# A two-stage kernel on eight cores: the own stage rewritten, two conv blocks' taps and the LayerNorm moved into the stage after it

**Profiler page.** One profiled execution on the slowest core, in us unless ns is written; L12 is line 12 of the kernel. 1 busy time (PEld: TensorE's weight loads), 2 busy tenths in 40 slices (PEclk: granted clock), 3 DMA queues, 4 the chain that ended last, 5 costly groups with the idle time before them and its releaser, 6 DMA issues.

```text
span 1411.8 us, 68980 instructions; the slowest of 8 cores (1396.9 to 1411.8 us)
## 1 busy us (share of the span) xinstructions
PE 1231.7 (87%) x30970; PEld 1093.0 (77%) x30970; DVE 871.5 (62%) x1977; ACT 736.3 (52%) x1708; POOL 634.4 (45%) x916
## 2 busy tenths in 40 slices
PE   4587864389999999999999999999999999997898
PEld 4577853378888888888888888888888888986563
DVE  2599984535656656576666656676656656664543
ACT  3232324457565566666565666666565666544421
POOL 1255641365455453635455453636455454431211
PEclk9798877689999999999999999999999999997899
DMA  7411141511010110101010101101010111006001
GB/s 163 91 60 60 61 142 45 146 61 63 4 63 4 63 33 35 38 29 63 5 63 4 63 34 34 40 26 64 4 64 4 64 34 57 10 6 222 3 17 45
DMA packets 46741, 73.81 MB, mean 52 GB/s; under 512 B 28880, under 2 KB 29776, under 8 KB 44400
## 3 DMA queue, kind: packets, MB, share of 16 engines
q1 hardware_dynamic: 46448, 69.40, 15.7%
HBM read 64.15 MB, written 5.24 MB: 49 GB/s over the span
## 4 chain that ended last, share of the span: by engine, by line
PE 60%; DVE 8%; ACT 8%; issue 4%; SPq 1%; DMA 1%; POOL 1%; ACTq 0%; DVEq 0%; POOLq 0%
PE b_acc L1662 26%; PE b_bank L1766 5%; PE b_bank L1750 5%; PE b_bank L1781 5%; DVE b_X_V L1526 3%; PE b_bank L1828 2%; PE b_acc L1693 2%; ACT b_xT L937 2%; PE b_acc L1681 2%; PE b_bank L1852 2%; PE b_bank L1794 1%; PE b_bank L1866 1%; PE b_bank L1963 1%; PE b_bank L1885 1%; ACT b_k_mod L1027 1%
## 5 line engine op out<-in xcount | busy, mean ns | idle before, releaser
L1662 PE MATMUL b_acc<-b_x_hi,b_w_hi 128*128 128x256 f32 x1152 | 339.7, 295 | 42.6 <-POOL b_x_lo L1192 33.1
L1662 PE MATMUL b_acc<-b_x_lo,b_w_hi 128*128 128x256 f32 x1152 | 339.7, 295 | 0.0
L1662 PE MATMUL b_acc<-b_x_hi,b_w_lo 128*128 128x256 f32 x1152 | 339.3, 295 | 0.0
L1662 PEld LDWEIGHTS b_acc<-b_x_hi,b_w_hi 128*128 128x128 f32 x1152 | 221.2, 192 | 47.7 <-POOL b_x_lo L1192 33.3
L1662 PEld LDWEIGHTS b_acc<-b_x_lo,b_w_hi 128*128 128x128 f32 x1152 | 221.2, 192 | 5.3 <-issue 0.8
L1662 PEld LDWEIGHTS b_acc<-b_x_hi,b_w_lo 128*128 128x128 f32 x1152 | 221.2, 192 | 4.6
L944 ACT ACTIVATE b_keep<-b_raw,b_mu 128x256 f32<-128x256 f32 x144 | 73.2, 508 | 282.7 <-DVE b_raw L1338 281.6
L1178 POOL COPY b_carry<-b_raw 128x1 f32<-128x1 f32 x144 | 34.7, 241 | 291.4 <-ACT b_raw L945 289.5
L595 PE MATMUL a_pj<-a_x_hi,a_w_hi 128*128 128x272 f32 x320 | 102.8, 321 | 48.0 <-DVE a_raw L549 28.1
L1338 DVE TENSOR_TENSOR b_raw<-b_acc,b_rs 128x256 f32<-128x256 f32 x144 | 60.0, 418 | 123.4 <-PE b_acc L1662 115.9
L1246 POOL TENSOR_TENSOR b_k_mod<-b_k_mod,b_mix 128x512 f32<-128x512 f32 x32 | 40.8, 1274 | 172.7 <-DVE b_log_W L1503 169.5
(11 more groups left out here) (219 smaller groups left out, 2980.4 us busy)
## 6 DMA issues: line engine op xcount, KB each, us to landing
b_xT<-in_xT_seen SPq DMA_DIRECT2D x16, 1024.0 KB, 4.8
b_xT<-in_x_seen SPq DMA_DIRECT2D x16, 1024.0 KB, 5.1
a_w<-in_w_units SPq DMA_DIRECT2D x20, 512.0 KB, 3.7
b_ow<-in_w_out SPq DMA_DIRECT2D x4, 1024.0 KB, 12.6
b_mix<-in_w_prefix SPq DMA_DIRECT2D x5, 576.0 KB, 10.7
a_xT<-in_xT_own SPq DMA_DIRECT2D x4, 544.0 KB, 9.9
a_x<-in_x_own SPq DMA_DIRECT2D x1, 2048.0 KB, 15.2
own_mix<-a_mix SPq DMA_DIRECT2D x8, 256.0 KB, 2.4
```

The costliest lines, as they stand in the source:

```text
L1662: last = pe.matmul(pj[g % 2], w[:, kb, cs], x[:, m % 2, kb], start=kb == 0 and n == 0, stop=kb == KB - 1 and n == 2)
```

**Timings so far.**

- time, median of 3 runs: 1427.47 us (1427.19 to 1437.17)
- profiled execution: its own time, its span: 1413.62 us, 1411.8 us
- spans of the 8 cores: 1396.9 to 1411.8 us
- busy, whole span: PE 1231.7 us (87%), DVE 871.5 (62%), ACT 736.3 (52%), POOL 634.4 (45%)
- chain that ended last: PE 60%, DVE 8%, ACT 8%, issue 4%
- GpSimd's low part of a unit's weights (L458), 20 of them: 2620 ns each
- VectorE's copy of a projection out of PSUM (L548, L549), 40 of them: 427 ns each

**Task.**

```python
h = rmsnorm(x, pre_g)
p = h @ w_in                                   # 1024 -> 29 units of 128 columns
ps = token_shift(p[..., :N_SHIFT], mu_shift)   # p + (previous row - p) * mu
r, k, v, z_r, wd, ad = split(ps)
w_log = -softplus(-(w0 + tanh(wd) @ w_up)) - 0.5; decay = exp(-exp(w_log)); a = sigmoid(a0 + ad @ a_up)
kk = normalised(k * k_k); k = k * (1 + (a - 1) * k_a)
o = wkv7_scan(r, decay, k, v, kk, a)           # 8 heads x 64, delta rule, chunks of 64
y_rwkv = (group_norm(o) + bonus) * silu(z_r)
u, gt, z_c = split(p[..., N_SHIFT:])
c = causal_depthwise_conv(u * sigmoid(gt), dw_w, dw_b)   # 512 channels, 31 taps
y_conv = silu(layer_norm(c, ln_g, ln_b)) * silu(z_c)
out = x + rmsnorm(concat(y_rwkv, y_conv) @ w_out, post_g)
```

**Change tried.** The squares of x for the RMS scale are summed by TensorE from x transposed, and x is scaled before it is split, so that projections are used straight out of PSUM. In the own stage only conv blocks 0 and 1 get their taps, all 31 on VectorE, six to a unit. Blocks 2 and 3 get theirs in the state stage (three steps after each projection unit of the slots before 0, three steps a slot from then on), and the LayerNorm and gates follow in slots 12 to 24. The split of the nine prefix units' weights moves into the own stage (hi on ScalarE, lo on VectorE), the first block's x and its squares too are loaded there, and the small constants come packed in three transfers instead of some twenty. Buffers that the moved work holds longer share their place with tiles that the last slots use.

```diff
+OWN_TAP_BLOCKS = 2
...
+TAPS_A_UNIT = 6
...
+            def prefix(kb):
...
+                sp.dma_start(first.rooms[r], inp["w_prefix"][kb * P:(kb + 1) * P, :]).then_inc(p_loaded[r], 16)
...
+            load_shapes(sp, s_loaded)
             for q in range(X_PARTS):
                 kbs = slice(q * KB // X_PARTS, (q + 1) * KB // X_PARTS)
                 sp.dma_start(xt[:, kbs], inp["xT_own"][:, kbs]).then_inc(x_loaded[q], 16)
                 if q == 0:
-                    weights(0)
...
+                    sp.dma_start(first.fixed[:], inp["fixed_consts"]).then_inc(f_loaded, 16)
+            weights(0)
             weights(1)
-            with nc.allow_non_contiguous_dma("small constants"):
...
+            sp.dma_start(small[:], inp["own_consts"]).then_inc(c_loaded, 16)
+            for o in range(2, units):
                 weights(o)
-                done = o - 4
...
+                for kb in prefix_after(o, 2):
+                    prefix(kb)
+                if o == 6:
+                    sp.dma_start(first.xt[:], inp["xT_seen"][0]).then_inc(first.x_loaded, 16)
+                if o >= 4 and OWN_ORDER[o - 4] < SHIFT_UNITS:
+                    store(o - 4)
+            for o in range(units - 4, units - 1):
+                store(o)
+            sp.wait_ge(plo_ready, KB)
+            sp.dma_start(first.x0, inp["x_seen"][0:RB, :].rearrange("(j p) d -> p j d", p=P)).then_inc(first.n_loaded, 16)
+            store(units - 1)
...
+            def split_prefix(kb):
+                r = kb % len(first.rooms)
+                act.wait_ge(p_loaded[r], 16 * (kb // len(first.rooms) + 1))
+                act.activation(first.whi[:, kb], first.rooms[r], ACT.Copy, scale=first.gcol[:, kb:kb + 1]).then_inc(phi_ready, 1)
             for kb in range(KB):
                 act.wait_ge(x_loaded[kb * X_PARTS // KB], 16)
-                act.activation(xhi[:, kb], xt[:, kb], ACT.Copy, scale=gcol[:, kb:kb + 1]).then_inc(hi_ready, 1)
-                if kb == 0:
+                if kb >= 2:
+                    act.wait_ge(sq_used, kb - 1)
+                act.activation(x2[:, kb % 2], xt[:, kb], ACT.Square).then_inc(sq_ready, 1)
+            act.wait_ge(setup, 1)
+            act.wait_ge(sq_used, KB)
+            act.activation(rsb[:].rearrange("p (h t) -> p h t", h=2), pss[:, :, 0:HB], ACT.Sqrt, scale=1.0 / D, bias=eps[:]).then_inc(std_ready, 1)
+            for kb in range(KB):
+                act.wait_ge(xs_ready, kb + 1)
+                act.activation(xhi[:, kb], xt[:, kb], ACT.Copy).then_inc(hi_ready, 1)
+                if kb == 1:
                     split(0)
-            split(1)
...
+                if kb == 5:
+                    split(1)
             split(2)
...
-            def products():
...
-                    act.activation(keep[:, n % 2], raw[:, b, HALO:], ACT.Copy, scale=mq[:, u:u + 1])
-                    act.activation(past[:, n % 2], raw[:, b, HALO - 1:OT - 1], ACT.Copy, scale=mu[:, u:u + 1]).then_inc(keep_ready, 1)
-                if o + 3 < len(OWN_ORDER):
+                    act.activation(keep[:, n % 2], pj[:, b, :, 2:2 + OWN // 2], ACT.Copy, scale=mq[:, u:u + 1]).then_inc(keep_ready, 1)
+                if o + 3 < units:
                     split(o + 3)
-                for _ in range(products_after(o)):
...
+                for kb in prefix_after(o, 4):
+                    split_prefix(kb)
...
-            pool.wait_ge(setup, 2)
...
+            for o in range(3, units):
+                low(o)
...
+            v.memset(eps[:], RMS_EPS).then_inc(setup, 1)
+            v.wait_ge(std_ready, 1)
+            ch.link(v.reciprocal(rsb[:], rsb[:]))
+            v.wait_ge(f_loaded, 16)
             for kb in range(KB):
+                v.scalar_tensor_tensor(xt[:, kb], xt[:, kb], first.gcol[:, kb:kb + 1], rsb[:], MUL, MUL).then_inc(xs_ready, 1)
+            for kb in range(KB):
+                v.wait_ge(xs_ready, kb + 1)
                 v.wait_ge(hi_ready, kb + 1)
-                v.scalar_tensor_tensor(xlo[:, kb], xt[:, kb], gcol[:, kb:kb + 1], xhi[:, kb].bitcast(F32), MUL,
...
+                v.tensor_tensor(xlo[:, kb], xt[:, kb], xhi[:, kb].bitcast(F32), SUB).then_inc(lo_ready, 1)
+            v.wait_ge(c_loaded, 16)
+            v.tensor_scalar(wcv, wcv, 0.5, None, MUL)
+            v.tensor_scalar(first.taps, first.taps, 0.5, None, MUL)
+            ch.link(v.tensor_scalar(mq[:], mu, -1.0, 1.0, MUL, ADD))
+            v.sem_inc(setup, 1)
+            def low_prefix(kb):
+                v.wait_ge(phi_ready, kb + 1)
+                v.wait_ge(lo_ready, KB)
+                v.scalar_tensor_tensor(first.wlo[:, kb], first.rooms[kb % len(first.rooms)], first.gcol[:, kb:kb + 1],
...
-                for t in range(2, TAPS - SIDE_TAPS):
-                    o = a if t % 2 == 0 else odd[:]
+                for t in range(2, TAPS):
+                    to = a if t % 2 == 0 else odd[:]
                     ch.wait(marks[t % 2])
-                    marks[t % 2] = ch.mark(v.scalar_tensor_tensor(o, g[:, tap0 + t:tap0 + t + OWN], wcv[:, k, t:t + 1], o,
+                    marks[t % 2] = ch.mark(v.scalar_tensor_tensor(to, g[:, tap0 + t:tap0 + t + OWN], wcv[:, k, t:t + 1], to,
                                                                   MUL, ADD))
-                    if t % 6 == 0:
+                    if t % TAPS_A_UNIT == 0:
                         yield
                 ch.wait(max(marks))
-                ch.link(v.tensor_tensor(a, a, odd[:], ADD))
-                v.wait_ge(tap_used, added(k, SIDE_TAPS - 1))
-                v.tensor_tensor(a, a, side[:, k % 2], ADD).then_inc(conv_ready, 1)
+                v.tensor_tensor(a, a, odd[:], ADD).then_inc(conv_ready, 1)
...
             for o, u in enumerate(OWN_ORDER):
                 b = o % 2
-                v.wait_ge(pj_filled, o + 1)
...
                 if U_U <= u < U_U + NP:
                     k = u - U_U
-                    v.wait_ge(raw_ready, o + 1)
+                    v.wait_ge(pj_filled, o + 1)
                     v.wait_ge(gate_ready, k + 1)
-                    v.scalar_tensor_tensor(G[:, k], th[:, k % 2], 1.0, raw[:, b], ADD, MUL).then_inc(glu_ready, 1)
+                    v.scalar_tensor_tensor(glu_halves(k), th[:, k % 2], 1.0, pj[:, b, :, 0:HB], ADD, MUL).then_inc(glu_ready, 1)
                 if u >= U_ZC:
                     k = u - U_ZC
                     v.wait_ge(tz_ready, k + 1)
-                    v.scalar_tensor_tensor(sz[:, k], sz[:, k], 1.0, raw[:, b, HALO:], ADD, MUL).then_inc(sz_ready, 1)
+                    v.scalar_tensor_tensor(sz[:, k], sz[:, k], 1.0, pj[:, b, 0], ADD, MUL).then_inc(sz_ready, 1)
+                if u < SHIFT_UNITS:
...
+                    v.scalar_tensor_tensor(mix[:, n % 2], pj[:, b, :, 1:1 + OWN // 2], mu[:, u:u + 1], keep[:, n % 2], MUL,
+                                           ADD).then_inc(mixed, 1)
                 if o >= 1:
 
                     next(pieces, None)
-                if o == NORM_AFTER:
...
+                for kb in prefix_after(o, 5):
+                    low_prefix(kb)
...
+            for kb in range(KB):
+                pe.wait_ge(sq_ready, kb + 1)
                 for h in range(2):
-                    hs = slice(h * HB, (h + 1) * HB)
...
+                    last = pe.matmul(pss[:, h, 0:HB], cst("ones"), x2[:, kb % 2, h * HB:(h + 1) * HB], start=kb == 0, stop=kb == KB - 1)
+                last.then_inc(sq_used, 1)
+            for o in range(2):
+                pe.wait_ge(whi_ready, o + 1)
+                pe.wait_ge(wlo_ready, o + 1)
+                products(o, (0, 2), 0, 1)
+            for o in range(2):
+                products(o, (1,), 0, 1).then_inc(pj_filled, 1)
...
+CONV = 12
+TAPS_EARLY = 3
...
+            def conv_step(s):
+                if s == CONV + 1:
+                    ring.wait_filled(act, ("mean", s))
+                    ring.drained(act.activation(tmp[1], ring[("mean", s)][:], ACT.Copy, scale=1.0 / DC), ("mean", s))
+                    ring.wait_drained(act, ("mean", s))
+                    act.sem_inc(cmean_ready, 1)
...
+                if s == CONV + 9:
+                    act.wait_ge(cnorm_ready, NP)
+                    for p in range(NP):
+                        last = act.activation(conv[:, p], conv[:, p], ACT.Identity, scale=first.cols[:, 1, p:p + 1], bias=first.cols[:, 2, p:p + 1])
+                    ch.link(last)
+                    for p in range(3):
+                        act.activation(tmp[p], conv[:, p], ACT.Tanh, scale=0.5).then_inc(ctanh_ready, 1)
+                if s == CONV + 11:
+                    act.wait_ge(yc_ready, 1)
+                    act.activation(tmp[0], conv[:, 3], ACT.Tanh, scale=0.5).then_inc(ctanh_ready, 1)
...
             slot(first_slot)
-            for kb in range(KB):
-                act.wait_ge(w_loaded[kb], 16)
-                act.activation(whi[:, kb], wst[kb], ACT.Copy, scale=gcol[:, kb:kb + 1]).then_inc(whi_ready, 1)
+            squares(0)
...
```

(140 more changed lines are left out.)

366 lines of the change are left out of this document (123 added, 243 removed).

**Forecast.** The prediction took VectorE, loaded by the conv taps, to bound the own stage: 1427 - 47 - 23 + 8 + 8 = 1373 us, 8 times in 10 between 1350 and 1396.

**Outcome.** New time over old: 0.947, so faster.

The kernel with the change took 1355.74 us (median of 4 runs, 1353.52 to 1359.95) where the kernel before took 1430.76 us; the ratio is 0.947, with an interval of 0.943 to 0.952. That is 75 us less. Runs in which the cores of one die had a lower clock are left out of all comparisons.

A forecast was written before the change was run, and what follows sets the result against it.

The forecast's parts named there:

- 47 and 23 us saved: Own stage ends near 192 us, not 239: minus 47; of 33 us between the stages 10 remain: minus 23.
- 8 and 8 given back: Ramp before slot 0: plus 8 us for about 27 taps; stage after it: plus 8 for 35 taps and LayerNorm.
- The own stage ends 47 us earlier: Own stage: VectorE has 62 taps, not 100, then TensorE sets the pace; end near 192 us, not 239.
- its whole 2.6: Own stage, each tap period: 2.6 us of VectorE time lost to the GpSimd subtraction per unit.
- 45, 88 and 49: Own stage: first two units filled at about 45 us, eleven units of about 8 us, then units of about 7.
- 10 us remain of the 33 between the stages: Stretch 239 to 272 us: weight splitting done earlier, constants in few transfers; 10 us remain of 33, minus 23.
- The ramp gives back 8 us for 27 taps: Ramp from 272 to 313 us: about 27 taps on a VectorE busy 14 of 41 us, plus 8 us.
- The slots give back 8 us for 35 taps and the LayerNorm: Stage after the ramp: work lies in VectorE's slack; waits in order and 3 us of extra matmul cost about 8.
- The forecast way to a slower kernel: Twenty slots: chains between TensorE and VectorE stretch 4 us each, ending near 1445 us; slower by over 1%: chance 0.03.

The follow-up runs named there:

- the second profile before: The kernel before, unchanged, profiled once more: state stage starts at 245.6 us, 1098.7 us from slot 0 to the end, span 1413.6 us by the median core.

**Why the prediction was right, and the steps in it that were mis-sized.**

The forecast was 1373 us, between 1350 and 1396, and faster; measured were 1355.7 us, 75 us less than before. The way was the one described, but the terms of the sum were off: the forecast was 47 and 23 us saved, 8 and 8 given back, in all 54 less; the profiled executions show about 75 and 12 saved, 12 and 10 to 12 given back, in all 63 to 68 less by the median core. So it was in part luck that the time still fell in the range: errors of 27 and 11 us in the two large terms had opposite signs. Over all compared runs the median core went from 1412 to 1414 us down to 1345, 67 to 69 us less; the slowest core, which the metric takes, lay 12 to 14 us above the median before and 9 us after, which is another 3 to 5; and the four runs that the 75 us are counted from lay 2 to 3 us above the thirteen others of the kernel before.

**The main cause.** The kernel got faster because the own stage, which VectorE and a LayerNorm chain paced, ends earlier. Before the change that stage was VectorE's for 204 us and then a LayerNorm chain's for 35; after it the state stage starts at 175 us instead of 244 to 246 (medians over the cores). Undoing the parts one after the other names the shares of these 69 to 71 us. With all taps back in the own stage the start moved by 14 us, with the LayerNorm back too by another 31. The remaining 24 to 26 us belong to the rest: projections taken straight out of PSUM, no side taps on ScalarE and GpSimd (put back alone, they cost 12.5 us), small constants in few transfers (the first gated input came at 45.4 us, not 56.6). Over the whole kernel, by the median core, the rest is worth 37 to 42 us (1371.7 against 1408.9 and 1413.6; some 15 of them in the ramp, whose weights are split beforehand), the LayerNorm's move 23.5 us, and the moved taps 2 us; over all compared runs it is 40 to 42, 21 and 5 us. The parts were undone in one order only, and the rest was not taken apart further.

**The own stage ends 47 us earlier.** Right in its mechanism, too small: VectorE's last step of the stage came at 165 us where 192 had been forecast and 239 was before. The forecast took 8 us for each of eleven units with taps and 7 for each of seven without. Measured were 6.9 (45 to 121 us) and 5.8. A subtraction of GpSimd cost a tap 2.1 us more, not its whole 2.6, and a tap 0.66 us from start to start; and without gaps TensorE had a grant of 1.00 from 120 us on where 0.84 was the mean of the stage before. That is 20 us. The forecast's own terms add up to 182 us (45, 88 and 49), not 192; 10 us stand in it without a name, and some 3 of them were needed.

The explanation of the 2.9 us of a tap (one multiply-and-add step of the conv over 512 columns) beside a GpSimd subtraction: in the traces a tap that starts while GpSimd subtracts ends about when the subtraction does. The Trainium skill, page "SBUF — State Buffer", section "SBUF: two separate sides", says that a VectorE instruction with two inputs in SBUF and a GpSimd instruction that reads SBUF share one pair of ports as an exclusive lock, and that the loser blocks for the whole instruction. The trace agrees (2.90 us beside a subtraction, 0.74 alone). With six of the 31 taps of two blocks given back to ScalarE and GpSimd, VectorE had 12 steps fewer and the state stage started 12.5 us later; there the steps in front of each projection took longer, so TensorE got its next unit later, though VectorE was done with its taps 2 to 8 us earlier.

**10 us remain of the 33 between the stages.** This step failed: the forecast left 10 us between the end of the own stage and the first row scale of the state stage. On the slowest profiled cores this time went from 34.6 us to 23.0. The weights were gone from it, but the constants arrived 11 us after the stage began (VectorE waited 7.1 us for them): they are packed in fewer transfers, yet 18 are still issued one after the other behind the barrier, 15 of them (7.0 us of issuing) for the constant shapes. And the wait from VectorE's last step to the stage's start grew from 6.0 us to 9.4 to 11.1 us, on all eight cores:

```profile
DVE b_W L1261 <- PEq L81: 10.2, 1, 10.2
DVE b_consts L1269 <- DMA b_lora_up<-in_a_up: 7.1, 1, 7.1
SPq L375 <- DMA own_mix<-a_mix: 5.8, 1, 5.8
```

The transfers show a likely reason. The queue issues the 1 MB load of the first block's x at 164.8 us and the last store of the own stage at 165.3 us, and the stage ends when that store has landed:

```profile
b_mix<-in_x_seen SPq DMA_DIRECT2D x1, 1024.0 KB, 6.0
own_mix<-a_mix SPq DMA_DIRECT2D x1, 256.0 KB, 6.2
```

The four stores of this size before it took 2.0 us. So the change itself put some 4 us into this gap; that the load ahead of the store is the cause fits these times, and with all taps back, where the store is no longer the last work of the stage, the wait was 4.7 to 6.7 us. The store issued ahead of the load was not tried. If it wins these 4 us, the moved taps are worth as much more (an estimate from these waits).

**The ramp gives back 8 us for 27 taps.** The ramp is the time from the state stage's start to slot 0. It gave back 11.6 us, by two runs without those taps (51.8 and 51.9 us to slot 0, against 63.4). Up to 2.6 us of it came through GpSimd, whose split of x took 8.2 us instead of 5.6 beside the taps.

**The slots give back 8 us for 35 taps and the LayerNorm.** The slots took 10 to 12 us more by the median core. The taps are 1 of them (1108.7 us against 1107.6 with the taps back in the own stage), the LayerNorm 3 to 7; the rest is within what the cores of one execution differ by and stays open. TensorE's clock does not show it: the mean grant from slot 0 on was 0.98 both in the second profile before and after the change, with 1098.7 and 1108.7 us. The forecast way to a slower kernel, 4 us lost in each of twenty slots, did not happen: the moved steps lie in VectorE's idle time.

**What to carry to other kernels.**

Before work is moved out of a stage, ask which engine would pace that stage without it: the moved taps lay beside idle time of VectorE that opened as soon as the rest had been removed, and were worth 2 to 5 us, while a short serial chain over three engines at the end of the stage was worth 21 to 23. A load that is issued just ahead of the last store of a stage can hold up the end of the stage: here the store took 6.2 us instead of 2.0. Work on GpSimd is not free help for a saturated VectorE: a tap beside GpSimd's subtraction took 2.9 us instead of 0.74. And a stage without gaps on TensorE is paced by the granted clock, so compare its length by core and by grant before a cause is named.

**What the runs showed of the hardware.**

Where TensorE worked without a gap in the own stage, a core's mean granted clock was either 1.00 or 0.81, on pairs of cores. With the taps left out cores 0 and 1 had 1.00 from 45 to 150 us and the six others 0.81, so that the same 18 units took 105 or 118 us: 1.12 times as long, not the 1.23 times that 1.00 to 0.81 would be. After the change cores 2 and 3 had 0.81 from 120 to 162 us; with the side taps put back it was all but cores 2 and 3. 0.81 is neither level but lies between 1.2 and 2.4 GHz for as long as the stretch lasts.

The Trainium skill, page "TensorE: Matmul & The Clock Gate", section "Seeing it yourself", tells of a peak-current limit that takes a whole die to 13/16 of the clock, 0.8125, once a third core of it runs dense matmuls. The value agrees with the 0.81 of the rows. The extent does not: cores 0 and 1 ran at 1.00 while cores 2 and 3 of their die had 0.81, and the measurement decides.
